# Issuing the eight tiles of x from ACT's queue in the first stage

## What was changed

ACT's queue issues all eight tiles of x before ScalarE's first activation. SP's queue keeps the conditioning row, mem, the columns of parameters and the weights, in the same order as before. The semaphores that x's tiles raise and the places they land in are the same.

```diff
     @block.sync
     def _(sp):
-        def x(k):
-            sp.dma_start(xs(k), a["xT"][k * P:(k + 1) * P, :]).then_inc(in_x[k], 16)
         memT = a["memT"].rearrange("(k p) s -> p k s", p=P)
         sp.dma_start(c_row, a["c_row"]).then_inc(in_c, 16)
         for i in range(2):
@@
             sp.dma_start(mT[:, k, :], memT[:, k, :]).then_inc(in_m[i], 16)
         sp.dma_start(col[:, :], a["cols"]).then_inc(in_p, 16)
         s["load"](sp, 0)
-        x(0)
-        x(1)
         s["load"](sp, 1)
-        x(2)
-        x(3)
         sp.wait_ge(c_silu, 1)
         sp.dma_start(env["c_d"], c_row).then_inc(c_stored, 16)
-        s["load"](sp, 2)
-        for k in range(HEADS, KD):
-            x(k)
-        for n in range(3, 2 * HEADS):
+        for n in range(2, 2 * HEADS):
             s["load"](sp, n)
@@
     @block.scalar
     def _(act):
+        for k in range(KD):
+            act.dma_start(xs(k), a["xT"][k * P:(k + 1) * P, :]).then_inc(in_x[k], 16)
         act.wait_ge(in_c, 16)
         act.activation(c_row, c_row, ACT.Silu).then_inc(c_silu, 1)
```

## The program it belongs to

```python
def rmsnorm(x, g):
    xf = x.astype(jnp.float32)
    y = xf * lax.rsqrt(jnp.mean(xf * xf, axis=-1, keepdims=True) + NORM_EPS)
    return (y * g.astype(jnp.float32)).astype(x.dtype)
...
        h = rmsnorm(x, norm_g[l])
        proj = h @ w_in[l]
...
        kv = rmsnorm(mem, mem_norm_g[l]) @ w_mem_kv[l]
```

## The kernel as it stood

| | |
|---|---|
| median of 3 runs | 1536.01 us (1535.52 to 1536.17) |
| the profiled execution's own time | 1537.28 us |
| its span on the slowest core | 1535.5 us (cores 1515.9 to 1535.5) |
| TensorE busy | 1282.8 us, 84% |
| VectorE busy | 830.8 us, 54% |
| ScalarE busy | 508.2 us, 33% |
| granted TensorE clock, 0 to 20 / 20 to 40 / 40 to 60 / 60 to 80 us | 0.92 / 0.83 / 0.74 / 0.87 |
| TensorE busy in the same four stretches | 6.11 / 12.16 / 16.23 / 14.70 us of 20 |

### Profiler output for the unedited kernel

The page is one execution under the profiler, slowest core; times in us unless marked ns, Lnnn a source line. Parts: engine busy times, 40 slices in busy tenths (PEclk is TensorE's granted clock), DMA queues, the critical chain, the costliest instruction groups (busy, mean ns, idle before and its releaser), DMA issues. The chain is left out here.

```text
span 1535.5 us, 19819 instructions; the slowest of 8 cores (1515.9 to 1535.5 us)
## 1 busy us (share of the span) xinstructions
PE 1282.8 (84%) x7822; PEld 1074.1 (70%) x7822; DVE 830.8 (54%) x1538; ACT 508.2 (33%) x963; POOL 156.0 (10%) x126
## 2 busy tenths in 40 slices
PE   4799998999988999988766877931457999999998
PEld 3577765877766676766645666720456999999998
DVE  3576854344444777777458888464884122043220
ACT  5532334455532455545430333224011211112111
POOL 0000000000000000000005144250732000000000
PEclk8899999999999999999877988975788999999999
DMA  6264530222344433332283433318997588888885
GB/s 208 92 209 142 186 131 29 69 69 69 98 157 159 137 114 109 122 124 97 82 274 133 132 128 139 122 43 207 189 208 204 195 285 288 285 294 279 296 289 165
DMA packets 105576, 251.67 MB, mean 164 GB/s; under 512 B 18438, under 2 KB 51846, under 8 KB 102792
## 3 DMA queue, kind: packets, MB, share of 16 engines
q1 hardware_dynamic: 100268, 225.42, 47.8%
q0 software_dynamic: 2912, 13.14, 2.5%
q10 hardware_dynamic: 2304, 11.85, 2.1%
HBM read 222.30 MB, written 28.07 MB: 163 GB/s over the span
## 5 line engine op out<-in xcount | busy, mean ns | idle before, releaser
L214 PE MATMUL half<-hH,wH 128*128 128x512 f32 x576 | 239.5, 416 | 21.2 <-ACTq L565 8.4
L214 PE MATMUL half<-hL,wH 128*128 128x512 f32 x576 | 229.2, 398 | 0.0
L214 PE MATMUL half<-hH,wL 128*128 128x512 f32 x576 | 229.1, 398 | 0.0
L2497 PE MATMUL tail_acc<-tail_h,tail_ring 128*128 128x131 f32 (+1 forms) x1792 | 202.0, 274 | 0.0
L2497 PEld LDWEIGHTS tail_acc<-tail_h,tail_ring 128*128 128x128 f32 x1792 | 201.5, 190 | 0.0
L214 PEld LDWEIGHTS half<-hH,wH 128*128 128x128 f32 x576 | 111.3, 193 | 51.7 <-issue 26.9
L214 PEld LDWEIGHTS half<-hH,wL 128*128 128x128 f32 x576 | 110.8, 192 | 24.9
L214 PEld LDWEIGHTS half<-hL,wH 128*128 128x128 f32 x576 | 111.3, 193 | 22.2 <-issue 1.2
L1251 PE MATMUL out_half<-out_mixH,out_wH 128*128 128x512 f32 x192 | 85.6, 446 | 32.4 <-DVE out_wL L1201 19.0
L2459 DVE TENSOR_TENSOR tail_scaled<-tail_acc,tail_rstd 128x131 f32<-128x131 f32 (+3 forms) x112 | 33.0, 294 | 126.0 <-PE tail_acc L2497 125.3
L2497 PE MATMUL tail_acc<-tail_g,tail_ring 128*128 128x128 f32 (+1 forms) x832 | 96.4, 275 | 0.0
(11 more groups left out here) (371 smaller groups left out, 2269.7 us busy)
## 6 DMA issues: line engine op xcount, KB each, us to landing
tail_ring<-in_w_ffn_in SPq DMA_DIRECT2D x88, 512.0 KB, 5.1
diff_w_ada<-in_w_ada SPq DMA_DIRECT2D x60, 512.0 KB, 3.8
w_stage<-in_w_in SPq DMA_DIRECT2D x36, 512.0 KB, 4.8
y_mlstm<-in_w_ada SPq DMA_DIRECT2D x36, 512.0 KB, 5.0
tail_ring<-in_w_ffn_out SPq DMA_DIRECT2D x32, 512.0 KB, 4.7
tail_ring<-in_conv_w_in SPq DMA_DIRECT2D x24, 512.0 KB, 5.2
tail_ring<-in_ssm_w_out SPq DMA_DIRECT2D x16, 512.0 KB, 7.2
prepared_tables<-prep_tables ACTq DMA_DIRECT2D x4, 1740.0 KB, 7.2
```

Of the source, the lines that this page charges most:

```text
L214: last = pe.matmul(bank(n, c0, c1), w[:, b, k * P:(k + 1) * P], s["rhs"](x, k)[:, c0:c1], start=(k == 0 and w is self.wH and x == 0), stop ...
L2497: last = pe.matmul(acc[t % NACC][:, s["c0"]:c1], ring[:, n % RING, j * P:(j + 1) * P], s["rhs"][:, k, s["c0"]:c1], start=(k == 0), stop=(k ...
```

## Expected

The prediction took chains from mem's norm through weight splits and x's sums of squares to bound the first 60 us. +3 - 5.3 - 4 gave about -6 us, of which it took 5: 1531 us, range 1525.5 to 1536.5.

## On the chip

Run time went up by 0.74%.

With x's tiles on ACT's queue the kernel took 1547.33 us (median of 4 runs, 1541.85 to 1549.36), beside 1535.76 us for the kernel before (4 runs, 1532.73 to 1536.17). The ratio is 1.0074, with a 95% interval of 1.0045 to 1.0103: slower. The forecast was 1531 us. Medians in this document are over all executions of a kernel, while ratios compare only executions without a slower state that some fall into, in which the cores of a die show a lower granted clock and take some per cent longer, so a ratio is not quite the quotient of two medians.

The account below looks back on a forecast made before the run.

Parts of the forecast that it names:

- What bounds the stage: First 60 us: chains bind, not an engine at its peak: mem's norm, then weight splits and x's sums of squares.
- a delay of mem passes on one for one: First stage: mem's delay, taken as 3 us, delays everything up to the first weight tile by the same amount.
- What the change removes: First 60 us: x's tiles 4 to 7 and loads 3 to 7 no longer queue late; gains 5.3 and 4 us.
- 5.3 us of ScalarE's waits: ScalarE before x's sum: waits of 1.05 us for x and 4.22 us for load 3 should go.
- 4 us from TensorE's clock: x's sum on TensorE: closing the idle gap gains about 2 us from four matmuls, 2 us from the next tile.
- What the change adds: Before mem's norm: eight ACT issues, 6 us mostly hidden, and x sharing the engines with mem, taken as 3 us.
- the term for the delay of mem: Mem's load: 1 MB more ahead of it, at most 4.8 us at 216 GB/s; taken as 3 us.
- The prediction's way to the other side: Start: all 4 MB of x precedes mem and first weights; norm 8 us late or more, clock low, 1540 us.
- "slower": Whole kernel: the outcome of a slower time, chance 0.12, against 0.62 faster by over 0.2% and 0.26 within 0.2%.

## Looking back

### Why the prediction was wrong

**The main cause.** The prediction was 1531 us, about 5 us faster. The change made the kernel slower instead (1547.33 us against 1535.76) because mem, the 1 MB load on which the whole first stage hangs, could be used only 13 us later: ScalarE's second square of mem started at 22.7 us instead of 9.4 on the mean of the cores. While ACT's queue carried x, the DMA engines gave both queues about as many packets (999 and 1166 in the first 20 us on core 0), and x's packets are 4 KB long and mem's 1 KB; so x moved 3.66 MB and everything on SP's queue 1.40 MB. Two variants of the changed kernel, run on another chip on which the kernel before took 1588 us, took the cause away. With nothing changed but mem's packets, made 4 KB long, the second square started at 12.5 us and the ratio to the kernel before was 1.0025, where the kernel before with the same packets had 1.0031. With x issued from the same queue but behind mem the second square started at 9.4 us, and the ratio was 1.0015. The change itself had 1.0074, and 1.0071 when it was repeated.

**What bounds the stage: right.** The prediction took the first 60 us for chains that start at mem's norm, and said that a delay of mem passes on one for one. On core 0 the root of mem's norm moved from 14.51 to 28.90 us, and the first split of a weight tile from 20.43 to 34.83: 14.4 us both.

**What the change removes: right on core 0.** It expected about 9 us back: 5.3 us of ScalarE's waits for x and for the fourth weight tile, and 4 us from TensorE's clock, which would no longer fall in the idle stretch ahead of the third group of matmuls in x's sum (the sum of squares of x). From mem's norm to the end of x's sum core 0 took 40.9 us before and 32.4 us after, 8.5 us less: 4.0 us of it ahead of that third group, where the waits were, and 4.5 us from its start on, where the four matmuls that had taken 3.78 us took 1.98 us. But core 0 was the worst case of the kernel before: on core 3 the wait for that weight tile was 0.17 us, not 4.22, on cores 2 and 3 the four matmuls had taken 1.98 us already, so there was no clock to win, and on the mean of the cores the same stretch went from 38.1 to 33.1 us, only 5 us less.

**What the change adds: here it failed.** The step that failed is the term for the delay of mem, which the prediction set at 3 us, and at 4.8 us at most, by letting as much x as mem, 1 MB, go ahead of it. The measured delay was 14.2 us on core 0 and 13.3 on the mean. The step shared the bandwidth by bytes. The runs show it shared by packets.

From 10 to 14 us, with work waiting on both queues, ACT's and SP's queue moved 263 and 278 packets of the changed kernel (core 0), which were 0.97 and 0.27 MB; 217 and 219 with mem in 4 KB packets (core 5); and 432 and 435 with x in 1 KB packets (core 5), which were 0.43 and 0.73 MB, so that there SP's queue, with weights in 4 KB packets, had the larger share of bytes. On each of the eight cores of these three profiles the two counts agree within 6%.

So 1024 packets of mem go through beside about 1024 packets of x, and these are 4 MB. An estimate from that: 5.2 MB together, 20.7 us at the 253 GB/s of the first 20 us, counted from the first transfers at about 2 us, gives 22.7 us; the second half of mem was used at 23.97. The lengths of the packets could have been read from the kernel before, in the shapes of the two arrays. The Trainium skill has the rule, in "DMA: Bandwidth & Descriptors", section "Queues, rings and completion order": each DMA engine round-robins between the queue rows it has work for, at packet granularity. A packet there is a group of descriptors, typically about 9 to 17, that is drained before the engine switches. This trace agrees as to turns that do not look at bytes, by the 263 and 278 packets, which are single rows as the profile counts them; how many rows one turn takes no run here shows.

**The sum.** With +14.4 and -8.5 us, x's sum on core 0 ends 5.9 us later (61.31 against 55.45). On cores that had less to win it is more, 16.2 us on core 3, and 9.4 us on the mean. All cores now end x's sum between 59.7 and 61.8 us, where they had spread from 44.6 to 55.5: a burden common to all replaced one that each core had in its own measure. The prediction's way to the other side came close: all of x ahead of mem, mem's norm 8 us late or more, and 1540 us. It named the right load and the right direction. But it took x to be served ahead of mem instead of beside it, its delay was short of the measured 14.4 us, and "slower" had a chance of only 0.12.

**What stays open.** The slowest core's time grew by 11.6 us and the cores' spans by 13.7 us on the mean (by 11.6 in the repetition), while x's sum explains 9.4 and 9.0 of it. The lag was still 9.5 and 9.0 us where the attention over mem begins, at about 95 us in the kernel before. It was 12.8 and 10.1 us where ScalarE begins on the mLSTM mixer, at about 238 us, and 12.9 and 12.5 us where the last stage of the second block, the tail, begins, at about 1187 us. So about 3.5 us more are lost between, and no run separates them.

The runs with mem on time were not repeated on the chip of the change itself. Up to the tail, though, the two chips are close, and there the runs can be compared: on the mean of the cores the tail began at 1187.5 and 1186.1 us in the kernel before, at 1200.4 and 1198.7 in the changed one, at 1189.6 with mem in 4 KB packets, at 1189.5 with x issued behind mem, and at 1191.6 in the kernel before with mem in 4 KB packets. Each number is from one profiled execution, in which single cores lie up to 14 us from the mean. With x in 1 KB packets, where mem was squared as late as in the change, the tail began at 1205.0 us and the ratio was 1.0121. So nearly all that the change lost comes back when mem is on time, but a gain over the kernel before does not show: with x behind mem the attention over mem began 3.2 us earlier than in the kernel before with mem in 4 KB packets (93.3 against 96.5 us on the mean), and still the ratio was 1.0015.

### What to carry to other kernels

A transfer that was first in its queue is not first any more when a second queue carries something at the same time. Count what goes ahead of it in packets, from the rows of the arrays in DRAM, and not in bytes: beside packets four times as long, the queue with the short rows got 28% of the bytes here (1.40 of 5.06 MB). If a stage hangs on a small transfer, give it the engines alone, by issuing the large ones behind it, or give it rows as long as the others'. Both undid the loss here, and neither made the kernel faster than before (1.0015 and 1.0025). Read the gain that is expected on all cores and not on the slowest one: 8.5 us on core 0 were 5 on the mean.

### What the runs showed of the hardware that had not been expected

- Two queues that both have work waiting share the DMA engines by packets, whichever has the longer ones. Between 10 and 14 us, ACT's and SP's queue moved 263 and 278 packets with x in 4 KB and mem in 1 KB rows (0.97 and 0.27 MB), and 432 and 435 with x in 1 KB rows and weights in 4 KB rows (0.43 and 0.73 MB). With 4 KB rows on both they moved 142 and 141 packets between 6 and 10 us (0.52 and 0.51 MB).
- Issuing is not a fixed cost. Four tiles of 512 KB in 4 KB rows kept ACT's queue 1.9 to 4.4 us; in 1 KB rows, on core 5, the first four took 2.89 us and the next four 18.08 us, while nothing else ran on ScalarE. The Trainium skill, in "Perfetto Trace Analysis", section "DMA Optimizations", names the generation of descriptors as a bottleneck that the issuing engine's slices show. The 18.08 us are slices of that kind, but whether they are generation is open: the jump after the first four tiles points, without being tested, to a queue that was full.
- Two chips gave 1535 and 1588 us for the same kernel, at granted clocks of about 0.923 and 0.887. Most of the difference lay in the tail of the second block. On core 0 its matmuls began over 376.8 us (1189.3 to 1566.1) in the changed kernel with mem in 4 KB packets, and over 332.3 us (1194.9 to 1527.2) in the kernel before on the other chip. From 1230 to 1500 us TensorE was busy throughout in both, at a granted clock of 0.85 against 1.00.
